# A fused decoder layer on eight cores: order of loads, transposes by DMA, a second h buffer, eight PSUM banks, a 128-row bias and another last tile

**Trace summary.** One profiled execution on the slowest core, in us unless ns is written; L12 is line 12 of the kernel. 1 busy time (PEld: TensorE's weight loads), 2 busy tenths in 40 slices (PEclk: granted clock), 3 DMA queues, 4 the chain that ended last, 5 costly groups with the idle time before them and its releaser, 6 DMA issues.

```text
span 642.4 us, 12763 instructions; the slowest of 8 cores (630.3 to 642.4 us)
## 1 busy us (share of the span) xinstructions
PE 537.5 (84%) x4258; PEld 273.7 (43%) x4313; DVE 407.4 (63%) x609; ACT 294.3 (46%) x386; POOL 314.0 (49%) x311
## 2 busy tenths in 40 slices
PE   0044885889999999999999899999999999898930
PEld 0031435435544554455444543464346534553310
DVE  4538804877568766775677468846884677247454
ACT  2341352653746364736483557355734662353021
POOL 8002013511728471857186606752675467513676
PEclk9999997989999999999999899999999999899975
DMA  8999999514421462147213920293027201602342
GB/s 154 198 210 170 154 194 204 107 65 139 162 34 66 152 214 33 66 138 227 34 66 95 269 35 34 71 287 73 33 69 231 34 34 63 203 11 57 102 161 98
DMA packets 42546, 76.22 MB, mean 119 GB/s; under 512 B 4561, under 2 KB 26705, under 8 KB 42354
## 3 DMA queue, kind: packets, MB, share of 16 engines
q1 hardware_dynamic: 32594, 59.74, 31.9%
q0 software_dynamic: 9888, 15.66, 15.9%
HBM read 64.57 MB, written 16.78 MB: 127 GB/s over the span
## 4 chain that ended last, share of the span: by engine, by line
PE 65%; DMA 13%; issue 6%; DVE 6%; POOL 4%; SPq 2%; ACT 2%; DVEq 0%; ACTq 0%; POOLq 0%
PE pF L369 39%; PE pF L437 13%; DMA win<-w_in 8%; PE pF L391 5%; DMA xin<-x 3%; PE pF L438 2%; PE pT L356 2%; SPq L283 2%; DMA fball<-x 1%; PE pF L414 1%; PE pF L400 1%; DVE arena L745 1%; PE pF L403 1%; POOL fball L1060 1%; POOL fball L1058 1%
## 5 line engine op out<-in xcount | busy, mean ns | idle before, releaser
L369 PE MATMUL pF<-hT,win 128*128 128x512 bf16 x1246 | 284.5, 386 | 14.6 <-DMA win<-w_in 8.2
L369 PEld LDWEIGHTS pF<-hT,win 128*128 128x128 bf16 x1280 | 125.2, 99 | 165.2 <-issue 26.4
L437 PE MATMUL pF<-wout,arena 128*128 128x512 bf16 x434 | 104.3, 380 | 1.5 <-issue 1.1
L596 ACT ACTIVATE fball<-fball,fstat 128x1024 f32<-128x1024 f32 x32 | 39.7, 1239 | 96.5 <-DVE fstat L833 96.3
L1058 POOL TENSOR_TENSOR fball<-fball,gpbt 128x1024 f32<-128x1024 f32 x31 | 72.9, 2353 | 12.5 <-ACT fball L596 12.5
L1060 POOL TENSOR_TENSOR fball<-fball,gpbt 128x1024 f32<-128x1024 f32 x31 | 72.9, 2352 | 4.4
L532 ACT ACTIVATE xn<-xin,lstat 128x1024 bf16<-128x1024 f32 x32 | 39.6, 1241 | 71.4 <-DVE lstat L727 71.3
L816 DVE SCALAR_TENSOR_TENSOR fball<-fball,pF 128x512 f32<-128x512 f32 x64 | 43.7, 683 | 44.1 <-PE pF L438 33.1
L1030 POOL TENSOR_TENSOR scr<-ubuf 128x527 f32<-128x527 f32 x32 | 34.1, 1065 | 63.2 <-ACT ubuf L561 40.3
L437 PEld LDWEIGHTS pF<-wout,arena 128*128 128x128 bf16 x448 | 39.9, 98 | 49.6 <-issue 9.5
L391 PE MATMUL pF<-v,wconv 128*128 128x64 bf16 x1280 | 41.7, 195 | 12.5 <-issue 6.7
(11 more groups left out here) (110 smaller groups left out, 685.1 us busy)
## 6 DMA issues: line engine op xcount, KB each, us to landing
xin<-x SPq DMA_DIRECT2D x32, 512.0 KB, 8.8
fball<-x SPq DMA_DIRECT2D x32, 512.0 KB, 8.0
y<-fball SPq DMA_DIRECT2D x32, 512.0 KB, 2.8
win<-w_in POOLq DMA_DIRECT2D x5, 1024.0 KB, 60.7
v<-vsrc SPq DMA_DIRECT2D x64, 68.0 KB, 2.6
arena<-arena SPq DMA_DIRECT2D x64, 64.0 KB, 2.4
wout<-w_ada POOLq DMA_DIRECT2D x4, 512.0 KB, 16.0
arena<-w_ada POOLq DMA_DIRECT2D x4, 512.0 KB, 34.8
```

Source lines behind the costliest of these rows:

```text
L369: ins = e.matmul(bk[:], lhsT=win[:, kc, m * 128:(m + 1) * 128], rhs=hT[:, kc, :], start=(kc == 0), stop=(kc == 7))
L437: e.matmul(bk[:], lhsT=lhs, rhs=wout[:, kc, h * 512:(h + 1) * 512], start=(kc == 0), stop=False)
L596: e.activation(out=fbuf[r], in_=fbuf[r], func=AF.Identity, bias=fnm[r][:], scale=frs[r][:]).then_inc(S["fin"], 1)
```

**Old kernel.**

| what | value |
|---|---|
| median of 3 runs (lowest to highest) | 645.47 us (640.26 to 664.99) |
| span of the profiled execution, slowest core | 642.4 us |
| spans of the 8 cores | 630.3 to 642.4 us |
| mean granted TensorE clock of the cores | 0.950 to 0.968 |
| TensorE matmul busy | 537.5 us, 84% |
| VectorE, GpSimd, ScalarE busy | 407.4, 314.0, 294.3 us |
| TensorE in 40 slices, tenths | `0044885889999999999899999999999999898930` |
| granted clock in 40 slices, tenths | `9999997989999999999999899999999999899975` |
| DMA engines in 40 slices, tenths | `8999999514421462147213920293027201602342` |
| chain that ended last, by engine | PE 65%, DMA 13%, issue 6%, DVE 6%, POOL 4% |

**Task.**

```python
# D_MODEL = 1024, BATCH = 4, SEQ = 8192
mod = silu(c) @ w_ada + b_ada
shift, scale, gate = split(mod, 3)
h = layer_norm(x) * (1 + scale) + shift
u_a, z_a, glu_b, z_b = split(h @ w_in + b_in)              # 512, 512, 1024, 512 columns
pooled = causal_multiscale_pool(u_a)                       # windows 2, 4, 8, 16, minus the token
y_a = (einsum("bsgc,gcd->bsgd", pooled, w_pool) + b_pool) * ls_pool * silu(z_a)
v = glu_b[..., :512] * sigmoid(glu_b[..., 512:])
v = causal_depthwise_conv(v, w_dw, b_dw)                   # width 31
v = silu(layer_norm(v) * ln_conv_g + ln_conv_b)
y_b = (v @ w_pw + b_pw) * silu(z_b)
y = concat(y_a, y_b) @ w_out + b_out
out = layer_norm(alpha * x + gate * y) * ln_post_g + ln_post_b
```

**Modification.**

- The weight tables, the modulation weights and x are loaded in another order; x parts 5 to 8 wait for the third weight block `win2`; the tables' load stands behind the first `w_in` block and the gate's weights behind all of `w_in`.
- Tile 0's stage is written apart, in another order. The gate's projection and the fold move into tile 1's stage; the fold is shared between VectorE and GpSimd. The convolution weights are built by 16 instructions instead of 8.
- From tile 2 on, the transposes of x are done by DMA from `xn` to `hT` on the sync queue, and ScalarE scales `hT` in place. There are two `hT` buffers. TensorE keeps the transposes of tiles 0 and 1, now in the common banks.
- All eight PSUM banks are in one ring (six and two before).
- `bprow` has 128 partitions, of which all but the first are zero, and the bias matmul takes all 128 rows.
- The last tile's x parts go to buffers of their own; six groups of tile 6's output projection stand ahead of the last pointwise projection (four before); the last two parts are finished on VectorE, and the last tile's standard deviations are taken on ScalarE.
- The GLU reads PSUM in its own order and writes with strides (before, the other way round).

```diff
@@ sp: sync queue
+            def turn_x(k, s):
+
+                e.wait_ge(S["xn"], 4 * k + s + 2)
+                e.wait_ge(S["ip"], 20 * (k - 1))
+                e.dma_start_transpose(out=hT[k % 2][:, :, s * 128:(s + 1) * 128],
+                                      in_=xn[:, s, :]).then_inc(S["d_tr"], 16)
...
-            for n in range(3, 5):
-                load_x(n)
-            e.dma_start(out=gate, in_=rows[0:1, :].broadcast_to([128, D])).then_inc(S["d_brow"], 16)
-            e.dma_start(out=boutst, in_=rows[1:2, :]).then_inc(S["d_bout"], 16)
+
+            e.wait_ge(S["d_win2"], 16)
             for n in range(5, 8):
                 load_x(n)
...
                 if b >= 1:
                     store(4 * (b - 1) + 2)
                     store(4 * (b - 1) + 3)
-                if b >= 0:
+                load_f(4 * b)
+                load_f(4 * b + 1)
+                if more:
                     for s in range(4):
-                        load_f(4 * b + s)
+                        turn_x(k + 1, s)
+                load_f(4 * b + 2)
+                load_f(4 * b + 3)
...
+                if not more:
+                    for s in range(4):
+                        load_f(NL + s)
                 to_channels(k)
@@ pe
-                e.matmul(bk[:], lhsT=onesbf[0:1, :], rhs=bprow[0:1, h * 512:(h + 1) * 512],
+                e.matmul(bk[:], lhsT=onesbf[:], rhs=bprow[:, h * 512:(h + 1) * 512],
                          start=False, stop=True).then_inc(S["op"], 1)
...
+            in_proj("za", 0, 0, 4)
+            in_proj("za", 0, 1, 5)
+            for i in range(4):
+                conv(0, i)
+            in_proj("za", 0, 2, 6)
+            in_proj("za", 0, 3, 7)
+            stats(0)
+            for q in range(4):
+                transposes(1, q)
+            for j in range(4):
+                in_proj("zb", 0, j, 16 + j)
...
-                elif k < NT - 1:
-                    transposes(k + 1, 0)
-                    transposes(k + 1, 1)
-                    out_proj(b, 0)
-                    out_proj(b, 1)
-                    transposes(k + 1, 2)
-                    transposes(k + 1, 3)
-                    for i in range(2, 8):
+                if k < NT - 1:
+                    for i in range(8):
                         out_proj(b, i)
                 else:
-                    for i in range(4):
+                    for i in range(6):
                         out_proj(b, i)
                     pointwise(k)
                     for g in range(4):
                         group_linear(k, g)
-                    for i in range(4, 8):
+                    for i in range(6, 8):
                         out_proj(b, i)
                     for i in range(8):
                         out_proj(k, i)
@@ act
             def h_out(k, c):
-                e.wait_ge(S["tr"], 4 * k + c // 2 + 1)
-                if c == 0:
-                    e.wait_ge(S["ip"], 20 * k)
-                e.activation(out=hT[:, c, :], in_=pT[(c // 2) % 2][:, (c % 2) * 512:(c % 2 + 1) * 512],
-                             func=AF.Identity, bias=modcol[:, c:c + 1],
...
+                else:
+                    e.wait_ge(S["d_tr"], 64 * (k - 1))
+                    src = hT[k % 2][:, c, :]
+                e.activation(out=hT[k % 2][:, c, :], in_=src, func=AF.Identity, bias=modcol[:, c:c + 1],
                              scale=modcol[:, 8 + c:9 + c]).then_inc(S["ht"], 1)
...
                 for i in range(4):
                     square(k, i)
...
+                for j in range(4):
+                    za_out(k, j)
+                    if more:
+                        h_out(k + 1, 2 * j)
+                        h_out(k + 1, 2 * j + 1)
@@ dve
-                e.scalar_tensor_tensor(out=vsrc[:, :, j, NH:VW], in0=phases(bank("a", k, j)[:]),
-                                       scalar=col(C_BIN + 8 + j), in1=phases(sig[:, j, :]),
+                e.scalar_tensor_tensor(out=vsrc[:, :, j, NH:VW].rearrange("p q t -> p t q"),
+                                       in0=bank("a", k, j)[:].rearrange("p (t q) -> p t q", q=NPH),
+                                       scalar=col(C_BIN + 8 + j),
+                                       in1=sig[:, j, :].rearrange("p (t q) -> p t q", q=NPH),
                                        op0=ALU.add, op1=ALU.mult).then_inc(S["v"], 1)
...
+            for c in range(NC16):
+                e.tensor_scalar(out=wconv[:].rearrange("p g d (q c) -> p (g d q) c", c=NC16)[:, :, c], in0=wtabt,
+                                scalar1=repi[:, c:c + 1], scalar2=None, op0=ALU.mult).then_inc(S["wconv"], 1)
...
+                    e.wait_ge(S["fin"], NL + 3)
+                    affine(NL + 2)
+                    n = NL + 3
+                    r = n % NF
+                    recip_f(n)
+                    chain(e.tensor_scalar(out=fb(n), in0=fb(n), scalar1=fmv[r][:, 0:1], scalar2=frs[r][:],
+                                          op0=ALU.subtract, op1=ALU.mult))
                     chained()
-                    e.tensor_tensor(out=fbuf[r], in0=fbuf[r], in1=gpbt[:, D:2 * D],
-                                    op=ALU.add).then_inc(S["affd"], 1)
+                    affine(n)
@@ pool
-            for g in (3, 2, 0, 1, 4):
-                e.dma_start(out=win[:, :, g * 512:(g + 1) * 512],
-                            in_=w_in[:, g * 512:(g + 1) * 512].rearrange("(k p) n -> p k n", p=128)
-                            ).then_inc(S["d_win%d" % g], 16)
+            load_win(3)
+            e.dma_start(out=wtabt, in_=wtab[:, :]).then_inc(S["d_wtab"], 16)
+            for g in (2, 0, 1, 4):
+                load_win(g)
+            e.dma_start(out=wpw[:], in_=w_pw.rearrange("(k p) n -> p k n", p=128)).then_inc(S["d_wpw"], 16)
+            e.dma_start(out=wpool[:], in_=w_pool.rearrange("g c d -> c g d")).then_inc(S["d_wpool"], 16)
             e.dma_start(out=wg, in_=w_ada[:, 2048:3072].rearrange("(k p) n -> p k n", p=128)
                         ).then_inc(S["d_wg"], 16)
```

More of the change, by code:

```diff
@@ L56 @@
     "dchain",
-    "identf", "l_rs", "halou", "halov", "wsum", "f_rs", "aff", "pchain",
+    "identf", "l_rs", "halou", "halov", "wsum", "f_rs", "foldp", "aff", "pchain",
 )
 def pf_groups():
-    order = [("mod", 0, 0)]
+    order = [("tph", 0, 0)] + [("tp", 0, q) for q in range(4)] + [("mod", 0, 0)]
     for k in range(NT):
@@ L171, in build_nc @@
         xn = sb("xn", [128, NSUB, D], BF16)
-        hT = sb("hT", [128, 8, TT], BF16)
+        hT = [sb("hT%d" % i, [128, 8, TT], BF16) for i in range(2)]
         ubuf = sb("ubuf", [128, 4, W], F32)
@@ L187, in build_nc, with fb @@
         tmph = sb("tmph", [128, HL], F32)
-        fbuf = [fball[:, i, :] for i in range(NF)]
+        hT0w = hT[0][:].rearrange("p a b -> p (a b)")[:, 0:2 * D].bitcast(F32)
+        flast = [xin[0][:], xin[1][:], xin[2][:], hT0w]
+        def fb(n):
+            return fball[:, n % NF, :] if n < NL else flast[n - NL]
         def av(i):
@@ L221, in bank, with bank16 @@
             return pF[place[kind, k, i] % NB]
+        def bank16(kind, k, i):
+            return bank(kind, k, i)[:].bitcast(BF16)
         def col(c, n=1):
@@ L436, in out_proj, with gate_rows @@
                            else ybk(b)[:, kc - 4, s * 128:(s + 1) * 128])
-                    e.matmul(bk[:], lhsT=lhs, rhs=wout[:, kc, h * 512:(h + 1) * 512], start=(kc == 0), stop=False)
-                e.matmul(bk[:], lhsT=onesbf[0:1, :], rhs=bprow[0:1, h * 512:(h + 1) * 512],
+                    e.matmul(bk[:], lhsT=lhs, rhs=wout[:, kc, h * 512:(h + 1) * 512],
+                             start=(kc == 0), stop=False)
+                e.matmul(bk[:], lhsT=onesbf[:], rhs=bprow[:, h * 512:(h + 1) * 512],
                          start=False, stop=True).then_inc(S["op"], 1)
+            def gate_rows():
+                e.wait_ge(S["rep"], 8)
+                e.wait_ge(S["d_wg"], 16)
+                for h in range(2):
+                    bk = take("gate", 0, h)
+                    for kc in range(8):
+                        ins = e.matmul(bk[:], lhsT=rep[:, kc, :], rhs=wg[:, kc, h * 512:(h + 1) * 512],
+                                       start=(kc == 0), stop=(kc == 7))
+                    ins.then_inc(S["gmod"], 1)
             e.wait_ge(S["init"], 1)
             e.wait_ge(S["xn"], 1)
+            bk = take("tph", 0, 0)[:].bitcast(BF16)
             for c in range(8):
-                ins = e.transpose(out=pT[0][:, c * HL:(c + 1) * HL], in_=xnh[:, c * 128:(c + 1) * 128],
+                ins = e.transpose(out=bk[:, c * HL:(c + 1) * HL], in_=xnh[:, c * 128:(c + 1) * 128],
                                   identity=ident[0:HL, 0:HL])
@@ L459, in pe @@
             ins.then_inc(S["mod"], 1)
-            for k in range(NT):
+            for j in range(4):
+                in_proj("sig", 0, j, 12 + j)
+            for j in range(4):
+                in_proj_halo("sigh", j, 12 + j)
+            for j in range(4):
+                in_proj("a", 0, j, 8 + j)
```

(118 more changed lines are left out.)

435 lines of the change are left out of this document (201 added, 234 removed), and 1 row of the table SEMS.

**Predicted.** TensorE was taken to set the time from tile 1 to tile 7. Savings of 12 + 10 + 12 + 17 = 51 us off 642.4 gave 591, stated as 594 us for what is given back; range 578 to 622.

**Effect.** Change in run time: +10.7%.

The changed kernel is slower. Its five runs have a median of 713.14 us (709.28 to 726.05); its ratio to the kernel before is 1.107, with a 95% interval of 1.094 to 1.121. The ratio leaves out runs in which one die ran at a lower clock, on either side, so it is not the quotient of the two medians (713.14 and 664.4 us in that comparison). The spans are 711.4 us for the slowest core after and 642.4 us before: 69 us to account for.

What follows compares the result with a forecast made beforehand.

Steps and rivals of the forecast that it cites:

- from tile 1 to tile 7 TensorE sets the time: Tiles 1 to 7: the chain of waits runs almost wholly over TensorE's matmuls, at about 65 us a tile.
- Transposes and bias off TensorE: Tiles 1 to 7: 12 us off for six tiles' transposes, 10 us off for the bias in 64 groups.
- Tile 0's stage: Start: the new order fills TensorE's waits for v (5.75 us) and hT (2.40 us); 12 us gained.
- give part of it back: Tile 0's stage: sixteen convolution-weight instructions ahead of the GLU return part of the gain; no separate size given.
- the gate only moves: Tile 0's stage: the 3.6 us gate projection changes place only; no cost was forecast for it.
- The end: Last tile: own buffers let TensorE end near 615 us and the kernel at 625 instead of 642, 17 us.
- The strongest rival named, the DMA transposes: Six stages: sync queue held or late landing, TensorE waits 10 us each, 654 us; slower by over 2%: 0.06.

**Why the prediction was wrong.**

The prediction was 594 us, faster; measured was a ratio of 1.107, 713.14 us. **The main cause is that the change lengthened and reordered the work of VectorE, and put work of ScalarE ahead of what VectorE waits for, until this ring and no longer TensorE set the stages. With that work put back, the kernel took 620.0 us, 0.967 of the time before.** It was put back in five steps: the GLU's and the convolution weights' contiguous writes, VectorE's order of pooling and convolution, the norms of x behind the GLU, and ScalarE's scaling of h behind the convolution's standard deviation. The loads, transposes by DMA, second h buffer, eight banks, 128-row bias and last tile stayed as changed. The largest part that was shown alone is the GLU's access pattern with its strided write, 2.29 instead of 1.13 us each, 32 times: put back in the changed kernel it gave 687.5 us (1.107 to 1.072), and added alone to the kernel before it cost 3.8%.

**Step that failed first: "from tile 1 to tile 7 TensorE sets the time", carried over to the changed kernel.** It held for the kernel before. VectorE was busy 44 to 46 us in stages of 65 to 69 us there, which reads as room to spare, but between TensorE's a projection and its u projection stands the GLU, and its start had a slack of only 1 to 2 us. That is what VectorE waited for TensorE ahead of the GLUs of one stage (15.0 us in 18 waits over the kernel before):

```profile
404.18 1.15 DVE L736 SCALAR_TENSOR_TENSOR vsrc<-pF,colt,arena 128x512 bf16<-128x512 f32 x1 [1.25 <-PE pF L369]
405.90 1.15 DVE L736 SCALAR_TENSOR_TENSOR vsrc<-pF,colt,arena 128x512 bf16<-128x512 f32 x1 [0.58 <-PE pF L369]
```

The prediction priced what left TensorE and took the GLU's new access pattern, VectorE's new order and the new place of ScalarE's scaling at nothing, without a reason, though the change has all three. In the changed kernel TensorE waits 47.9 us for GLUs ahead of its pooling matmuls. From the start of one stage's pointwise projection (its mark) to the next, the steady stages took 76.2 us instead of 65.8; in one of them TensorE's gaps around the pooling matmuls were 9.5 us.

**The slower clock was a part of it.** Windows of the changed kernel over the u projection behind the gaps and over the za projection of the same stage (columns: from and to, length; busy PE, PEld, DVE, ACT, POOL; granted clock, DMA share, GB/s):

```profile
469.00:478.50 9.50, 9.18 (x32) 3.71 (x34) 4.80 (x9) 3.10 (x4) 1.50 (x2) 0.74 0.76 217
485.00:492.00 7.00, 6.97 (x41) 3.31 (x41) 1.98 (x3) 5.78 (x8) 4.04 (x4) 1.00 0.91 254
```

Behind the gaps the mean granted clock is 0.74, so part of the window ran at the lower of the two levels, 1.2 GHz, and the same number of matmuls took 9.4 instead of 6.9 us. In stages 2 to 7 the u projection took 8.8 to 10.0 us, so each of them paid some 2 to 3 us for having waited. A steady stage of the kernel of 620.0 us, 63 us long, has a mean granted clock of 1.00.

**Transposes and bias off TensorE, 22 us forecast: about right in size, hidden in the changed kernel.** The bias with 128 rows costs 0.22 us behind a group of eight matmuls instead of 0.32, and the group 1.73 instead of 1.83: 1.94 us for nine matmuls where it was 2.15, 0.21 us a group (forecast: 0.15). With the work of VectorE and ScalarE put back, the five intervals from stage 2's mark to stage 7's take 61.9 us each instead of 65.8, 19.5 us together. The forecast makes 3.2 us a stage of it, 2.0 for the transposes and 0.15 for each of eight groups, and 3.9 us were measured.

**Tile 0's stage, 12 us forecast as a gain: it cost 9.5 us.** TensorE's first projection did begin earlier, at 45 instead of 58 us, with less loaded ahead of its weights. The forecast named the instructions for the convolution weights, "now ahead of the GLU", and said that they would "give part of it back". They took it all: 44.5 us on VectorE ahead of the first GLU, with TensorE waiting 30.4 us at one point. They stood ahead of the GLU before as well, but there they took 22.3 us, half of it while x was still loading. With contiguous writes (22.0 us, all in one place) the mark of stage 1 stood at 141 to 144 us in four kernels, 1 to 4 us better than before, and not more, because TensorE then waited 17 to 20 us for the transfer of v behind the weight loads. The early stage also has a cost that the forecast took for a mere move ("the gate only moves"): with the gate and the fold in stage 1, the interval from its mark to stage 2's took 75.1 us in the kernel of 620.0 us, 64.7 us before. GpSimd's share of the fold takes 14.2 us there; its window sums stand behind it, VectorE waits 7.45 us for them, and TensorE 8.76 us for VectorE.

**The end, 17 us forecast: 12.9 us, once VectorE is in time.** In the changed kernel it was lost again (105.3 us behind stage 7's mark, 103.4 before), as stage 7 was slow like the others. In the kernel of 620.0 us it is 90.5 us.

**The strongest rival named, the DMA transposes, was the wrong suspect.** They behave as hoped. The changed kernel's DMA issues have them with a median of 5.5 us from issue to landing:

```profile
hT<-xn SPq DMA_TRANSPOSE x24, 5.5
```

In the changed kernel neither ScalarE nor TensorE waits for one, and in the 620.0 us kernel neither does. They cost only where ScalarE's program put their reader ahead of something urgent: with VectorE's work put back but ScalarE's scaling of h still ahead of the standard deviation, ScalarE waited up to 4.49 us for them and VectorE up to 9.13 us for ScalarE, and the kernel took 661.65 us; moving the scaling behind it, with the transposes kept, gave 620.0 us. The Trainium skill, page "Advanced Engine Details and Errata", section "X-Bar Transpose (TRN2)", says that such transposes are as fast as ordinary transfers; the trace agrees only roughly: 5.5 us to landing for 128x1024 bf16, against 2.8 us for a store of twice the bytes and 8.9 us for a load of twice the bytes.

In sum, over the kernel of 620.0 us against the one before: 2.9 us gained at the start, 10.4 us lost from stage 1's mark to stage 2's, 19.5 us gained in the five intervals behind it and 12.9 us at the end, 24.9 us between the spans of 642.4 and 617.5 us. What was foreseen at 51 us is worth about half, and in the changed kernel all of it was covered by 69 + 25 = 94 us, which came back when the work of VectorE and ScalarE was put back.

**What to carry to other kernels.**

Where one engine sets the time, price the diff on the other engines too, and find how much slack each has at the point where the bound engine takes its result: a busy share of 65 to 71% said nothing of 1 to 2 us of slack at the GLU. An engine's program is a queue, so whatever is placed ahead of the instruction that frees the bound engine's buffer (a norm that waits for another engine, a scaling that waits for a transfer) adds its wait to it. When several such places are changed at once, put them back one on top of the other: here one fix uncovered the next wait, and with four of them put back the kernel was still 2.4% slower than before, and the fifth made it 3.3% faster.

**What the runs showed of the hardware.**

A strided bf16 write was dear on VectorE in both places where the change put one. The GLU of 512 elements a partition took 2.29 us with bf16 outputs 544 bytes apart and both inputs read in order. It took 1.08 to 1.13 us with outputs side by side and both inputs read at a stride of eight elements, and an instruction of its form and shape with everything in order took 0.68 us (the gating product, 19.0 us for 28). So a strided write cost far more than strided reads. The convolution weights took 2.78 us for 1280 outputs 32 bytes apart (one tensor and a scalar) and 2.79 us for 2560 outputs side by side (two tensors), but no run has these two patterns with the same operation. The Trainium skill, page "SBUF — State Buffer", section "Door 1: The DMA port swizzle", says that SBUF is accessed in lines of 16 bytes and that each access to a new line pays. By that rule both strided writes pay for every element, and the trace agrees: the GLU's shape took 2.29 against 0.68 us, and an output of the weights 2.17 against 1.09 ns.

TensorE's one-row bias matmul cost more than a full one: 0.32 us behind its group against 0.22 us with 128 rows, and the eight matmuls next to it 1.83 against 1.73 us.

VectorE's products on one element a partition (the norms' last step) took 0.16 us in the changed kernel's stage shown where GpSimd was idle or on small work, and 1.80 and 1.62 us at its GLUs, where each ended within 0.02 us of the end of a GpSimd multiply of 2.35 us. The kernel before has two of 1.38 and 1.15 us in the same place, so they are no part of the loss by themselves.
